# Forming mirror-image sums and differences on GpSimd ahead of the transposing matmuls, with the transposing one step later

## The edit

GpSimd forms the sum and the difference (`pair`: an addition into a new buffer, then a subtraction in place) right after ScalarE has evicted the convolved tiles. TensorE transposes each with one matmul per block in place of two accumulating ones. The transpositions move one step back in the order (own: from p - 6 to p - 7; context: from ch - 2 to ch - 3); those of own chunk 7 stand behind the first two `fwd` stages of the long convolution.

```diff
-            o += [("trp", p - 6), ("trm", p - 6)]      # was behind cv of step p
+            o += [("trp", p - 7), ("trm", p - 7)]      # now behind hu "own" of step p
+        if 4 < p <= 12:
+            o.append(("fold", p - 5))                  # behind cv "oth" of step p
...
             if ch < 12:
                 out.append(("hu", t, ch))
+            if 2 < ch <= 10:
+                out.append(("trc", t, ch - 3))
             if ch > 0:
                 out.append(("cv", t, ch - 1))
-            if 1 < ch <= 9:
-                out.append(("trc", t, ch - 2))
+            if 0 < ch <= 8:
+                out.append(("foldc", t, ch - 1))
...
-    o += forward(0)
+    first = forward(0)
+    o += first[:2] + [("trp", 7), ("trm", 7)] + first[2:]
...
+    SUMS = [bf(1024 + 512 * i, 512) for i in range(2)]; SUMC = [bf(104448 + 256 * i, 2, 128) for i in range(2)]
...
-            pe.matmul(ps, lhsT=own, rhs=first, start=True, stop=False)
-            return pe.matmul(ps, lhsT=oth, rhs=other, start=False, stop=True)
...
-            pe.wait_ge(A.sem, A["cv", "oth", ch])
+            pe.wait_ge(G.sem, G["sum" if name == "trp" else "diff", ch])
             for b in range(4):
                 sl = slice(b * 128, (b + 1) * 128)
-                ins = folded(ps[:, sl], CV["own", ch % 2][:, sl], CV["oth", ch % 2][:, sl], ch, sign)
+                ins = pe.matmul(ps[:, sl], lhsT=src[:, sl], rhs=IDENT if ch < 4 else HALF, start=True, stop=True)
...
-            pe.wait_ge(A.sem, A["cv", t, ch])
-            c = CV[t, ch % 2]
-            for m, sign in ((0, 1), (1, -1)):
+            pe.wait_ge(G.sem, G["diff", t, ch])
+            for m in range(2):
                 for s in range(2):
-                    ins = folded(ps[:, (2 * m + s) * 128:(2 * m + s + 1) * 128], c[:, s * 256:s * 256 + 128], c[:, s * 256 + 128:s * 256 + 256], ch, sign)
+                    src = CV[t, ch % 2][:, s * 256:s * 256 + 128] if m else SUMC[ch % 2][:, s, :]
+                    ins = pe.matmul(ps[:, (2 * m + s) * 128:(2 * m + s + 1) * 128], lhsT=src, rhs=IDENT if ch < 4 else HALF, start=True, stop=True)
...
+        def pair(first, second, total, *name):
+            pool.tensor_tensor(out=total, in0=first, in1=second, op=ALU.add).then_inc(G.sem, 1); G("sum", *name)
+            pool.tensor_tensor(out=first, in0=first, in1=second, op=ALU.subtract).then_inc(G.sem, 1); G("diff", *name)
+
+        def fold(ch):
+            if ch >= 2:
+                pool.wait_ge(P.sem, P["trp", ch - 2])
+            pool.wait_ge(A.sem, A["cv", "oth", ch])
+            pair(CV["own", ch % 2], CV["oth", ch % 2], SUMS[ch % 2], ch)
+
+        def foldc(t, ch):
+            if ch >= 2:
+                pool.wait_ge(P.sem, P["trc", t, ch - 2])
+            pool.wait_ge(A.sem, A["cv", t, ch])
+            c = CV[t, ch % 2].rearrange("p (s b t) -> p s b t", s=2, b=2)
+            pair(c[:, :, 0, :], c[:, :, 1, :], SUMC[ch % 2], t, ch)
```

More of the change, by code:

```diff
@@ L159, in stage_order @@
             o.append(("hu", "own", ch))
+        if p > 6:
+            o += [("trp", p - 7), ("trm", p - 7)]
         if p == 1:
@@ L167, in stage_order @@
             o.append(("cv", "oth", PARTS["own"][p - 1]))
-        if p > 5:
-            o += [("trp", p - 6), ("trm", p - 6)]
+        if 4 < p <= 12:
+            o.append(("fold", p - 5))
         if 6 <= p < 10:
@@ L343, in lay_out @@
     RST = SM[:, 616:624]; NMR = SM[:, 624:632]
-    IDENT = bf(0, 128); NIDENT = bf(128, 128); HALF = bf(256, 128); NHALF = bf(384, 128)
+    IDENT = bf(0, 128); HALF = bf(256, 128)
     ONESF = fl(512, 128); ONESB = bf(768, 128); SCB = bf(896, 8, 2)
@@ L559, in cv, with tr @@
             ins.then_inc(P.sem, 1); P("cv", t, ch)
-        def folded(ps, own, oth, ch, sign):
-            first = IDENT if ch < 4 else HALF
-            other = {(0, 1): IDENT, (1, 1): HALF, (0, -1): NIDENT, (1, -1): NHALF}[ch // 4, sign]
-            pe.matmul(ps, lhsT=own, rhs=first, start=True, stop=False)
-            return pe.matmul(ps, lhsT=oth, rhs=other, start=False, stop=True)
-        def tr(name, ch, sign):
+        def tr(name, ch, src):
             ps = B.take(name, ch, ring=ALL)
             pe.wait_ge(*B.free(name, ch))
-            pe.wait_ge(A.sem, A["cv", "oth", ch])
+            pe.wait_ge(G.sem, G["sum" if name == "trp" else "diff", ch])
             for b in range(4):
                 sl = slice(b * 128, (b + 1) * 128)
-                ins = folded(ps[:, sl], CV["own", ch % 2][:, sl], CV["oth", ch % 2][:, sl], ch, sign)
+                ins = pe.matmul(ps[:, sl], lhsT=src[:, sl], rhs=IDENT if ch < 4 else HALF, start=True, stop=True)
             ins.then_inc(P.sem, 1); P(name, ch)
@@ L862, in tensor_program @@
         pe.wait_ge(V.sem, V["ones"])
-        stages = dict(z=z, eo=eo, norm=norm, sums=sums, ada=ada, kd=kd, rms=rms, hu=hu, cv=cv, trp=lambda ch: tr("trp", ch, 1), trm=lambda ch: tr("trm", ch, -1),
+        stages = dict(z=z, eo=eo, norm=norm, sums=sums, ada=ada, kd=kd, rms=rms, hu=hu, cv=cv, trp=lambda ch: tr("trp", ch, SUMS[ch % 2]), trm=lambda ch: tr("trm", ch, CV["own", ch % 2]),
                       trc=trc, fwd=fwd, inv1=inv1, inv2=inv2, cfwd=cfwd, cinv1=cinv1, cinv2=cinv2, kvo=kvo, so=so, q=q_, k=k_, v=v_, sg=sg,
@@ L1584, in sq @@
             pool.tensor_tensor(out=NSQ[t][k % 4], in0=NSQ[t][k % 4], in1=NSQ[t][(k - 1) % 4], op=ALU.add).then_inc(G.sem, 1); G("sq", t, k)
+        def pair(first, second, total, *name):
+            pool.tensor_tensor(out=total, in0=first, in1=second, op=ALU.add).then_inc(G.sem, 1); G("sum", *name)
+            pool.tensor_tensor(out=first, in0=first, in1=second, op=ALU.subtract).then_inc(G.sem, 1); G("diff", *name)
+        def fold(ch):
+            if ch == 0:
+                pool.wait_ge(P.sem, P["kd", 0, "s", 3, 2])
+            if ch >= 2:
[3 more added lines that the diff above has]
+        def foldc(t, ch):
+            if t == "c0" and ch == 0:
+                pool.wait_ge(P.sem, P["kd", 1, "c", 0, 2])
+            if ch >= 2:
[3 more added lines that the diff above has]
+            pair(c[:, :, 0, :], c[:, :, 1, :], SUMC[ch % 2], t, ch)
         def mods(i):
@@ L1667, in gpsimd_program @@
         pool.dma_start(out=WHU, in_=weights(win_d, 2048, 1536)).then_inc(L_whu.sem, 16); L_whu("all")
-        stages = dict(diag=diag, sq=sq, mods=mods, wkv=wkv, wqg=wqg, wro=wro, gates=gates, who=who, wo_=wo_, ffn=ffn)
+        stages = dict(diag=diag, sq=sq, fold=fold, foldc=foldc, mods=mods, wkv=wkv, wqg=wqg, wro=wro, gates=gates, who=who, wo_=wo_, ffn=ffn)
         for stage, *args in ORDER:
```

## The program it belongs to

```
u = short_conv3(hu, conv_w, conv_b, grid_w)      # hu: 1536 channels
hv, hx1, hx2 = split(u, 3)                       # 512 channels each
z = hx1 * long_conv(hv, kers[0], hb[0])          # long_conv: FFT over the sequence
z = hx2 * long_conv(z, kers[1], hb[1])
y_hy = z @ w_hy_o
```

## Where the time went without the edit

| | value |
|---|---|
| median of 3 runs | 1018.43 us |
| profiled execution, its own time | 1021.02 us |
| its span on the slowest core (core 7) | 1019.5 us |
| spans of the 8 cores | 1015.1 to 1019.5 us |
| TensorE matmul (PE) busy | 949.1 us, 93% |
| VectorE (DVE) busy | 478.1 us, 47% |
| ScalarE (ACT) busy | 406.5 us, 40% |
| GpSimd (POOL) busy | 85.5 us, 8% |
| share of PE in the chain that ended last | 85% |
| mean granted TensorE clock, core 7 | 0.964 |

### One profiled run, no edit

One profiled execution on the slowest core, in us unless ns is written; L12 is line 12 of the kernel. 1 busy time (PEld: TensorE's weight loads), 2 busy tenths in 40 slices (PEclk: granted clock), 3 DMA queues, 4 the chain that ended last, 5 costly groups with the idle time before them and its releaser, 6 DMA issues.

```text
span 1019.5 us, 15293 instructions; the slowest of 8 cores (1015.1 to 1019.5 us)
## 1 busy us (share of the span) xinstructions
PE 949.1 (93%) x5072; PEld 448.1 (44%) x5072; DVE 478.1 (47%) x907; ACT 406.5 (40%) x710; POOL 85.5 (8%) x107
## 2 busy tenths in 40 slices
PE   4769998999998979999997999999999999999995
PEld 1224454355543435555453444444444444444442
DVE  4882756914256486645685555532122222322223
ACT  3774677453770333464536544332113111131111
POOL 5723000000010101000000200200000000000000
PEclk9858999999998989999999999999999999999999
DMA  9982671380069534944140698599410002100022
GB/s 178 221 142 64 143 166 42 62 176 2 1 97 130 63 42 61 164 78 94 53 136 21 119 216 161 119 179 168 73 52 11 32 23 71 42 10 32 32 74 102
DMA packets 73764, 93.07 MB, mean 91 GB/s; under 512 B 2936, under 2 KB 49720, under 8 KB 73434
## 3 DMA queue, kind: packets, MB, share of 16 engines
q0 software_dynamic: 47952, 45.88, 31.7%
q1 hardware_dynamic: 25738, 46.23, 14.8%
HBM read 123.29 MB, written 14.68 MB: 135 GB/s over the span
## 4 chain that ended last, share of the span: by engine, by line
PE 85%; DVE 6%; ACT 3%; issue 3%; DMA 2%; another core or an unknown queue 1%; DVEq 0%; SPq 0%; ACTq 0%; POOLq 0%
PE ps L848 22%; PE ps L859 11%; PE ps L534 7%; PE ps L799 7%; PE ps L680 5%; PE ps L826 4%; PE ps L673 3%; PE ps L815 3%; PE ps L510 3%; PE ps L602 3%; PE ps L629 2%; DMA arena<-w_ada 1%; PE ps L617 1%; PE ps L462 1%; PE ps L513 1%
## 5 line engine op out<-in xcount | busy, mean ns | idle before, releaser
L848 PE MATMUL ps<-arena 128*128 128x512 bf16 x1056 | 228.9, 379 | 0.0
L848 PEld LDWEIGHTS ps<-arena 128*128 128x128 bf16 x1056 | 103.4, 98 | 125.6 <-issue 1.7
L1533 DVE TENSOR_TENSOR arena<-ps,arena 128x512 bf16<-128x512 f32 x66 | 45.6, 691 | 170.8 <-PE ps L848 170.8
L859 PE MATMUL ps<-arena 128*128 128x512 bf16 x528 | 114.5, 379 | 0.0
L1123 ACT ACTIVATE arena<-ps 128x512 f32<-128x512 f32 x66 | 39.3, 595 | 145.9 <-PE ps L848 145.5
L534 PE MATMUL ps<-arena 128*128 128x512 bf16 x352 | 85.2, 388 | 6.9 <-DMA arena<-w_in 6.9
L1112 ACT ACTIVATE arena<-arena 128x512 f32<-128x512 f32 x48 | 30.2, 630 | 146.2 <-DVE arena L1511 127.3
L799 PE MATMUL ps<-arena 128*128 128x512 bf16 x384 | 87.9, 379 | 0.0
L1511 DVE SCALAR_TENSOR_TENSOR arena<-ps,sm,arena 128x512 f32<-128x512 f32 x48 | 36.0, 749 | 97.8 <-PE ps L859 82.6
L859 PEld LDWEIGHTS ps<-arena 128*128 128x128 bf16 x528 | 51.6, 98 | 62.3
L680 PE MATMUL ps<-arena 128*128 128x512 bf16 x288 | 68.2, 386 | 0.0
(11 more groups left out here) (225 smaller groups left out, 1277.6 us busy)
## 6 DMA issues: line engine op xcount, KB each, us to landing
arena<-w_f POOLq DMA_DIRECT2D x10, 1024.0 KB, 34.5
arena<-xT SPq DMA_DIRECT2D x4, 2048.0 KB, 20.7
arena<-w_ada POOLq DMA_DIRECT2D x16, 512.0 KB, 8.4
arena<-w_in POOLq DMA_DIRECT2D x8, 1024.0 KB, 17.8
arena<-xT SPq DMA_DIRECT2D x24, 256.0 KB, 8.1
x1s<-arena SPq DMA_DIRECT2D x24, 256.0 KB, 7.4
arena<-x1s SPq DMA_DIRECT2D x24, 256.0 KB, 2.6
yT<-arena SPq DMA_DIRECT2D x24, 256.0 KB, 2.0
```

The lines of the kernel that those rows point to most:

```text
L848: ins = pe.matmul(ps, lhsT=w[cb][:, k, c:c + 128], rhs=HT[t][:, k, :], start=k == 0, stop=k == 7)
L859: ins = pe.matmul(ps, lhsT=WF2[k][:, oc * 128:(oc + 1) * 128], rhs=UT[:, k, :], start=k == 0, stop=k == 21)
L1533: v.tensor_tensor(out=UT[:, ch, :], in0=B["fb", t, ch], in1=SA[ch % 2], op=ALU.mult).then_inc(V.sem, 1); V("ut", t, ch)
```

## Expected

TensorE was taken to bound the kernel where the change acts; 7.0 us from 128 fewer matmuls plus 1.0 us from a shorter wait made 8.0 us, some 0.5 us perhaps given back: 1011 us, range 1006.5 to 1015.

## Timing with the edit

New time over old: 1.0071, so slower.

The changed kernel took 1026.99 us in the median of 4 runs (1025.38 to 1027.16), beside 1018.37 us for the kernel before, now the median of 4. The ratio over all these runs is put at 1.0071, with a 95% interval of 1.0053 to 1.0089: slower by about 7 us (the two medians lie 8.6 us apart), where 7 us faster had been forecast. Some executions of any of these kernels run longer with the cores of a die at a lower granted clock; ratios and mean spans here leave them out.

The account below looks back on a forecast made before the run.

Parts of the forecast that it names:

- 128 matmuls fewer, 0.055 us each, are worth 7.0 us: TensorE's transpositions: 64 matmuls fewer for the sample sets and 64 for the two context sets, about 7.0 us, nearly all on the path.
- GpSimd's pair fits into the context step: Context chunks: a GpSimd pair takes about 1.8 us and is ready before its transposition with over 1 us to spare.
- The strongest way to a slower kernel: Context chunks: GpSimd operations of 1.7 us or more make a 3.4 us pair exceed the 2.7 us step; about 1022 us.
- The wait of 3.8 us at the end of the sample chunks: TensorE's wait for ScalarE: two forward stages, about 3.5 us, now precede the last transpositions, a GpSimd pair joins; 1 us gained.
- chunk 6 may wait too: End of the sample chunks: a possible wait for chunk 6, named beside the 1 us gain but given no time.
- Nearly all that TensorE saves lies on the path: Where the change acts, 126 to 285 us, TensorE is nearly always busy; some 0.5 us may return to shorter gaps between engines.

## Review

### Why the prediction was wrong

The forecast was 1011 us; the kernel took 1027. The main cause of its being slower than before is a load that the sum did not look at. In the changed kernel the fourth table of the second filter is asked for 1.2 to 1.8 us behind two 512 KB loads of weights, where it used to be 0.16 to 1.79 us ahead of them. It lands after 10.3 us instead of 4.2 (on the slowest cores), TensorE waits 2.3 to 7.5 us, and it then runs for 5 us at half of the full clock. Holding the weights back until the table was asked for brought the changed kernel from 1.0071 to 1.0009 of the time before; asking for the table late in the unchanged kernel made that 0.91% slower, and holding the weights back in it changed nothing that can be told (0.9990).

Between the forecast and the measured ratio lie some 15 us. The order of the loads is 6.3 of them. Most of the rest, 9 to 10 us, is the part of the change that acts on the core's own sample: some 4 us faster by the forecast, 5.4 us slower in the runs with the loads in order.

Point by point:

- *128 matmuls fewer, 0.055 us each, are worth 7.0 us.* Right for the two context sets, the other half of the change: their two stretches shortened by 2.1 and 1.6 us. With GpSimd forming the pairs (sum and difference) of the context sets alone the kernel took 0.9956 of the time before, 4.5 us less, where those 64 matmuls were worth 3.5. In the sample chunks nothing was left of it: TensorE's new waits there, mostly for VectorE, came to 3.5 us, all that the 64 matmuls had saved. With these 64 put back, GpSimd's sample pairs gone, the new order kept and the loads in order, the kernel took 1.0001, with the pairs 1.0009.
- *GpSimd's pair fits into the context step.* Right, with more to spare than thought: 0.67 us for 256 columns where 0.9 had been taken, and a step of 2.66 us. The strongest way to a slower kernel, 1.7 us or more for one context operation, did not happen; the kernel became slower in another way.
- *The wait of 3.8 us at the end of the sample chunks shrinks by about 1 us, since two forward stages (the long convolution's first products) fill it.* This step failed. What had been counted came out nearly as taken: 0.8 us for ScalarE and 2.3 us for GpSimd's last pair, 3.1 in place of 3.8. What had been named (chunk 6 may wait too) but given no time is the eviction of chunk 6. The list of stages orders every engine. Moving the transpositions of chunk 6 one step back put ScalarE's eviction of them behind five modulations of the next input and the small constants of the other branch (decay), for which ScalarE waits 2.5 us on VectorE. TensorE waited 3.2 us for that eviction and then ran 4 us at a granted clock of 0.52; the forward products took 22.7 us instead of 15.0. With the sample chunks in the new order and no GpSimd pairs there they still took 22.3; with the loads in order and the decay constants moved out of the way, 18.4, and that kernel took 0.9961 of the time before.
- *Nearly all that TensorE saves lies on the path, and some 0.5 us is given back.* This step failed too. Before, TensorE came to the second filter's tables early (on the slowest core it waited there 0.9 us for VectorE, whose multiplications ran from 178.4 to 195.8 us); TensorE being early is what put the table's load ahead of the weights. Nothing in the forecast asked which transfers hang on which engine's progress. It also took VectorE's speed as given, while the pairs lengthened its two-operand operations from 0.745 to 0.964 us in the mean, and TensorE waited for them.

The account, in shares of the time before: the context half -0.44%; the sample half +0.53% with the loads in order (1.0009 less 0.9956), of which moving the decay constants takes 0.48 back (1.0009 less 0.9961); the order of the loads +0.62%. These are differences of ratios with intervals of about 0.0015 to 0.0018 on either side. How much of the sample half is GpSimd's pairs alone, the slowest core does not tell: 1.0001 without them and 1.0009 with them lie within the intervals. The mean span of the eight cores does: without the sample pairs, and with their 64 matmuls back, it was 1013.4 us, with them 1015.9, with the context half alone 1011.6. So of the 4.3 us that the sample half adds to that mean, the order makes 1.8 and the pairs 2.5 beyond what they save. How the pairs' cost divides into VectorE's longer operations and the lower clock behind TensorE's waits stays open.

### What to carry to other kernels

Where loads start on the progress of different engines, write down by how much one is ahead of the next; a margin of 0.16 to 1.79 us was all that kept a needed table ahead of weights that TensorE used 15 to 17 us later, and one explicit wait that fixed the order cost nothing that could be told. When one list orders all engines, moving a stage on TensorE moves its eviction too: look at what now stands before it on the evicting engine. Taking work from a busy engine pays by stages: the context chunks returned all that was forecast, and the sample chunks, where TensorE then waited for VectorE and ScalarE, returned nothing.

### What the runs showed of the hardware

A 512 KB table load took 4.2 us when asked for ahead of two 512 KB loads from GpSimd's queue and 10.3 us when asked for 1.8 us behind them (3.6 to 5.4 and 6.7 to 11.9 us over the cores). A bf16 sum of 128x256 took 0.67 us on GpSimd and one of 128x512 took 1.15 us, up to 1.66 us while VectorE worked on two SBUF operands; one pair lengthened five of VectorE's operations from 3.39 to 5.19 us together. TensorE's granted clock, 1.00 ahead of the waits, was 0.52 behind one of 3.2 us and 0.50 behind one of 5.9 us.
